# One sweep of the FFN up projection moved from whole-k products to seven block products

### What is the reference?

```python
x = x + rmsnorm(y, norm_mix_post[l])                 # after the mixer
h = rmsnorm(x, norm_ffn_pre[l])                      # 512 x 1024
u = jnp.einsum('bsd,df->bsf', h, w_up[l])            # w_up: 1024 x 5632
up = jnp.pad(u, ((0, 0), (CONV_WIDTH - 1, 0), (0, 0)))
u = conv_b[l] + sum(conv_w[l, j] * up[:, j:j + S] for j in range(CONV_WIDTH))
a, b = jnp.split(u, 2, axis=-1)
f = jax.nn.gelu(a, approximate=True) * b
y = jnp.einsum('bsf,fd->bsd', f, w_down[l])
x = x + rmsnorm(y, norm_ffn_post[l])
```

### What was edited?

PLAIN becomes 1: sweep 1 is made of block products too, so that only sweep 0 is plain. The first 16 units after sweep 0 are given by a list that mixes sweeps 1, 2 and 3. Bank pairs and raw buffers are renumbered, and the places of the convolution's steps on ScalarE and VectorE are set by hand for sweeps 1 to 3.

```diff
-PLAIN = 2
+PLAIN = 1
...
-_steady += [(at, ("plain", PLAIN - 1, j)) for j, at in enumerate((1, 2, 6, 8))]
+_start = [(1, 1), (2, 1), (1, 2), (1, 3), (7, 1), (2, 2), (4, 1), (7, 2), (6, 1), (2, 3), (5, 1), (4, 2), (3, 1), (6, 2),
+          (7, 3), (5, 2)]
...
-UP_UNITS = [("plain", 0, j) for j in range(4)] + [u for _, u in sorted(_steady, key=lambda e: e[0]) if u not in _tail] + _tail
+UP_UNITS = [("plain", 0, j) for j in range(4)] + _start + [u for _, u in _steady if u not in _start + _tail] + _tail
...
-PLAIN_DONE = UP_AT["plain", PLAIN - 1, 3] + 1
+PLAIN_DONE = 4
...
-    return (4, 5, 3, 0, 2, 1)[CHAIN_ORDER.index((STAGE[p][0], g)) % RAWS]
+    return (0, 5, 3, 1, 2, 4)[CHAIN_ORDER.index((STAGE[p][0], g)) % RAWS]
...
-        UP_BANK = [(0, 1, 5, 6), (2, 3, 4, 7)]
-        X_BANK, Y_BANK = [(0, 1), (2, 3), (4, 5)], [6, 7]
+        UP_BANK = [(0, 1, 5, 6)]
+        X_BANK, Y_BANK = [(2, 3), (0, 1), (4, 5)], [6, 7]
...
-        DOWN_BANK = {1: (0, 1), 5: (2, 3), 6: (6, 7), 4: (4, 5), 3: (2, 3), 7: (6, 7), 2: (0, 1)}
+        DOWN_BANK = {1: (0, 1), 5: (4, 5), 6: (6, 7), 4: (2, 3), 3: (4, 5), 7: (6, 7), 2: (0, 1)}
...
# TensorE, up_product
                 if p == 1 and done < 3:
-                    pe.wait_ge(gtap0, (1, 3, 4)[done])
-                    pe.wait_ge(vtap0, (1, 3, 2)[done])
+                    pe.wait_ge(t_sum, 8)
+                    if done:
+                        pe.wait_ge(gtap0, done)
+                        pe.wait_ge(vtap0, 1)
...
-                if p == 7 and done < 2:
-                    pe.wait_ge(vtap0, (2, 4)[done])
+                if p == 7 and done == 1:
+                    pe.wait_ge(vtap0, 2)
...
# ScalarE, up_post
-                if p == 6 and done and i < SWEEP - 1:
+                if p == 6 and done >= 2 and i < SWEEP - 1:
                     gate_gelu(i - 1, 0)
-                if p == 2 and done >= 2:
+                if p == 2 and done >= 3:
                     gate_gelu(i - 2, 1)
-                if p == 5 and i < SWEEP - 1:
+                if p == 5 and done != 1 and i < SWEEP - 1:
                     value_tap2s(i)
+                if (p, done) == (7, 2):
+                    gate_gelu(PLAIN, 0)
+                if (p, done) == (5, 1):
+                    gate_gelu(PLAIN, 1)
+                if (p, done) == (1, 3):
+                    value_tap2s(PLAIN + 1)
...
# VectorE, up_post
-                if p == 1 and i - 2 >= PLAIN:
+                if p == 1 and i - 2 > PLAIN + 1:
                     value_row(i - 2, 0)
+
+                if (p, i) == (4, PLAIN + 1):
+                    value_row(PLAIN, 0)
+                if (p, i) == (6, PLAIN + 1):
+                    gate_row(PLAIN, 0)
+                if (p, i) == (7, PLAIN + 2):
+                    gate_row(PLAIN, 1)
+                if (p, i) == (1, PLAIN + 3):
+                    f_tiles(PLAIN)
+                if (p, i) == (3, PLAIN + 1):
+                    value_row(PLAIN + 1, 0)
...
```

More of the change, by code:

```diff
@@ L1058, in _ @@
                     pe.wait_ge(w_lo, lo_count(UP0 + n))
-                    if j == 0:
-                        pe.wait_ge(t_sum, 8)
                     column_unit(UP0 + n, bank[UP_BANK[i][j]], 0, 24)
@@ L1862, in up_post @@
                     value_row(i, 1)
-                if p == 4 and i > PLAIN and not end:
+                if p == 4 and i > PLAIN + 1 and not end:
                     gate_row(i - 1, 0)
-                if p == 6 and i > PLAIN:
+                if p == 6 and i > PLAIN + 1:
                     gate_row(i - 1, 0 if end else 1)
@@ L1868, in up_post @@
                     gate_row(SWEEP - 2, 1)
-                if p == 7 and i - 2 >= PLAIN:
+                if p == 7 and i - 2 > PLAIN:
                     f_tiles(i - 2)
```

### Where does the old version spend its time?

One profiled execution on the slowest core, in us unless ns is written; L12 is line 12 of the kernel. 1 busy time (PEld: TensorE's weight loads), 2 busy tenths in 40 slices (PEclk: granted clock), 3 DMA queues, 4 the chain that ended last, 5 costly groups with the idle time before them and its releaser, 6 DMA issues. The chain is left out here.

```text
span 621.5 us, 9963 instructions
## 1 busy us (share of the span) xinstructions
PE 606.3 (98%) x3710; PEld 530.6 (85%) x3710; DVE 473.7 (76%) x678; ACT 364.0 (59%) x569; POOL 144.2 (23%) x145
## 2 busy tenths in 40 slices
PE   7999999999999999999999999999999999999996
PEld 7888778788787877889989999999999987787885
DVE  3657548656855885978965588888998898999786
ACT  5558337536743852773844566666666656656661
POOL 4313103111310302411021222223122222432213
PEclk9999999999999999999999999999999999999999
DMA  8834223322422254571477988998898958998923
GB/s 265 240 106 131 85 69 102 101 61 74 135 67 68 101 195 161 192 231 35 102 175 144 182 177 152 219 196 167 149 235 174 178 118 163 162 222 207 230 94 135
DMA packets 87785, 93.27 MB, mean 150 GB/s; under 512 B 3049, under 2 KB 72345, under 8 KB 87746
## 3 DMA queue, kind: packets, MB, share of 16 engines
q0 software_dynamic: 26352, 35.15, 33.0%
q1 hardware_dynamic: 61394, 57.59, 29.0%
HBM read 90.62 MB, written 2.12 MB: 149 GB/s over the span
## 5 line engine op out<-in xcount | busy, mean ns | idle before, releaser
L693 PE MATMUL bank<-hT,ws 128*128 128x256 f32 (+1 forms) x1656 | 295.4, 332 | 0.7 <-DVE work L1618 0.6
L693 PEld LDWEIGHTS bank<-hT,ws 128*128 128x128 f32 x1656 | 245.7, 190 | 28.4 <-issue 2.8
L693 PE MATMUL bank<-yT,ws 128*128 128x256 f32 x864 | 106.8, 283 | 0.8 <-DVE gains L1837 0.8
L693 PEld LDWEIGHTS bank<-yT,ws 128*128 128x128 f32 x864 | 105.1, 192 | 1.3 <-issue 1.2
L693 PE MATMUL bank<-ws,yT 128*128 128x512 f32 x366 | 86.5, 392 | 1.5 <-DVE ws L1930 1.5
L693 PEld LDWEIGHTS bank<-ws,yT 128*128 128x128 f32 x366 | 67.9, 188 | 15.9 <-DVE ws L1930 1.9
L1366 ACT ACTIVATE ws<-raw 128x1024 fp32r<-128x1024 f32 x46 | 48.7, 1060 | 45.1 <-PE bank L693 45.1
L1816 DVE TENSOR_TENSOR ws<-raw,ws 128x1024 fp32r<-128x1024 f32 x46 | 56.1, 1220 | 15.2 <-ACT ws L1366 15.2
L1520 DVE TENSOR_TENSOR ws<-raw,ws 128x1024 fp32r<-128x1024 f32 x47 | 57.5, 1225 | 5.8 <-ACT ws L1104 5.3
L668 POOL DMA_DIRECT2D raw<-in_w_up_dram x27 | 34.7, 1284 | 108.1 <-DVE ws L1816 103.6
L1104 ACT ACTIVATE ws<-raw 128x1024 fp32r<-128x1024 f32 x48 | 50.7, 1058 | 15.1 <-PE bank L693 10.8
(11 more groups left out here) (173 smaller groups left out, 792.3 us busy)
## 6 DMA issues: line engine op xcount, KB each, us to landing
raw<-in_w_in_dram SPq DMA_DIRECT2D x28, 512.0 KB, 4.1
raw<-in_w_up_dram POOLq DMA_DIRECT2D x27, 512.0 KB, 6.3
raw<-in_w_up_dram SPq DMA_DIRECT2D x23, 512.0 KB, 5.7
raw<-in_w_out_dram SPq DMA_DIRECT2D x16, 512.0 KB, 3.4
late<-in_w_up_dram SPq DMA_DIRECT2D x12, 512.0 KB, 5.7
raw<-in_w_down_dram POOLq DMA_DIRECT2D x12, 512.0 KB, 8.1
late<-in_w_up_dram POOLq DMA_DIRECT2D x9, 512.0 KB, 5.9
raw<-in_w_down_dram SPq DMA_DIRECT2D x9, 512.0 KB, 5.3
```

The costliest lines, as they stand in the source:

```text
L693: return nc.tensor.matmul(dst, st, mv, start=start, stop=stop, skip_group_check=onto)
```

### What were the times without the change?

| what | value |
|---|---|
| time, median of 3 runs (all) | 622.44 us (622.18 to 623.11) |
| the profiled execution's own time / its span | 623.34 us / 621.5 us |
| TensorE matmul (PE) busy | 606.3 us, 98% |
| VectorE (DVE) busy | 473.7 us, 76% |
| ScalarE (ACT) busy | 364.0 us, 59% |
| GpSimd (POOL) busy | 144.2 us, 23% |
| granted TensorE clock, mean | 0.998 of full speed |

### Faster or slower?

The edit cost 1.2% of the run time.

The changed kernel takes 629.86 us (median of 4, 629.67 to 630.13) against 622.45 us before (622.18 to 623.11). The ratio is 1.0119, with a 95% interval of 1.0104 to 1.0134: 7.4 us slower. The span of the profiled execution is 627.9 us (before 621.5 us).

What follows compares the result with a forecast made beforehand. The prediction took TensorE to bound the kernel through the up projection. Saved matmuls of -1.6 us and a new TensorE wait of +4.3 us summed to +2.7 us, hence 625.1 us, range 622.9 to 627.2 us.

Steps and rivals of the forecast that it cites:

- The direction, and the wait of product 2: After sweep 0, TensorE waits some 4.3 us for ScalarE's copy of product 1; slower by over 0.2%, chance 0.74.
- What is saved: TensorE's up projection: four plain units cost 21.8 us, seven block units 20.2 us, so 1.6 us less.
- The clock: TensorE's clock might drop in the pause before product 2, making the time more; no size given.
- Later neighbours in the new order have a unit between producer and user, about 2.9 us, which covers a copy of 0.58 us.: Later in the new unit list, TensorE was to have no new wait for ScalarE's copies; nothing added to the sum.
- The range: Whole kernel: 622.9 to 627.2 us around 625.1 us.

### Why the prediction missed the size

The main cause of the 7.4 us is the order of work in ScalarE's list against the new order of units (a unit is one product of a sweep, 24 matmuls). Sweep 1's products 1 and 2 now follow each other right after sweep 0, and product 2 may start only once ScalarE has copied product 1 away; that copy of 0.58 us stands behind a gelu, a block split and a weight split. TensorE stood still for 4.57 us and then ran most of its next unit at half clock (1.2 GHz of 2.4), 1.27 us lost. Moving that copy alone ahead brought nothing (629.8 us), because the copy of product 7, which product 4 waits for, then stood behind a weight split that waited for a transfer; moving both copies ahead brought the kernel to 624.4 us, 5.4 us less than with the one, with the order of units and all the computation unchanged.

- *The direction, and the wait of product 2.* Forecast: TensorE stands for about 4.3 us for the copy that ends near 309.4 us. Measured: 4.57 us. Right; that the work ahead of the copy would not shift with the new order was right too.
- *What is saved.* Forecast from unit lengths of 5.44 and 2.88 us: 1.6 us. The trace leaves 1.1 us after the waits and the low clock are taken out; the difference of 0.5 us is not assigned.
- *The clock.* The prediction named a clock drop in the pause and left it out of the sum. It was worth 1.3 us: the unit behind the pause took 4.50 us, and 3.23 us with the pause filled by 36 idle matmuls, when the clock stayed full and the kernel took 628.2 us. This step failed too: a term that was sized at nothing. The mean clock of 0.998 before says nothing of a pause, because that kernel had none there.
- *Later neighbours in the new order have a unit between producer and user, about 2.9 us, which covers a copy of 0.58 us.* This step failed. It looked at copies alone, and at their length alone. Sweep 4's product 1 waits for sweep 1's gate taps (convolution steps that read the banks it writes) on VectorE, which was busy for 9.7 of the 10 us from 345 to 355, and lost 1.65 us; product 3 of sweep 3 lost 0.68 us behind a sum. With the taps put ahead of one weight split, the first of these fell to 0.5 us. The sum that product 3 of sweep 3 waits for stands in VectorE's list behind a weight split and a product of 1.2 us each; moving it was not tried. Copies were not safe either: with the first copy ahead, product 4 of sweep 1 waited 2.68 us for the copy of product 7, though a unit stood between them.
- *The range.* 622.9 to 627.2 us leaned on +2.7 us; with the clock (1.3) and the two later waits (2.3) the same sum gives +6.3 us, or 628.7 us. Of the 1.1 us to the measured 629.86 us, 0.3 us are the longer first pause and 0.5 us the smaller saving; the rest is not assigned.

A further mistake came with the experiments: I took the first wait, once removed, for time gained. The next wait on the same path was 2.7 us and again cost the clock. In the changed kernel it could not be seen, as the pause had given the transfer the time that it needed.

### What carries over to other kernels?

When a reordering puts a producer and its user next to each other, look where the hand-over stands in the list of the engine in between, and put short copies that TensorE waits for ahead of splits that are done for later units or that wait for a transfer. Check every kind of hand-over at the seam, also the reuse of a bank several units later. A pause of TensorE can cost more than its length: the two pauses of 4.57 and 2.68 us had slow matmuls behind them. And what the removal of one wait is worth is not known until the next one on the path is.

### What did the runs show of the hardware?

The price of a pause was not its length alone. After the pauses of 4.57 and 2.68 us the granted clock was 0.50 (1.2 GHz), and the next unit was longer by 1.3 us in the first case and by 1.5 us in the second; after 1.65 us and 1.00 us it stayed at 1.00. And doing more can be quicker: 36 useless matmuls in the pause made the changed kernel 1.7 us faster, of which 1.3 us are the clock.

Accumulating transfers of 512 KB took 5.9 to 6.8 us to land between 300 and 330 us in the changed kernel, and 6.0 to 10.4 us in the one with a single copy ahead, where three issues lay within 4.1 us (312.87, 315.14 and 316.98 us). That kernel's times also spread most, 627.85 to 630.75 us. The long transfers alone do not explain it: with both copies ahead they took 5.8 to 10.6 us, and the times lay between 624.15 and 625.04 us. The spread goes with the clock instead: the quickest of the four executions had a mean granted clock of 0.999, the two slowest 0.992. Which of their matmuls ran slowly was not recorded.
